# Giving expert outputs back to tokens: eight blocks behind the gate product, or spread over the up product and the turn

## The chip, the cores and the metric

One core of a Trainium2 chip runs the kernel. The metric is the device time of one execution in microseconds. Before the change it is 901.77 us, the median of three runs (901.22 to 902.71).

## What is computed

One decoder layer over 256 tokens with 2048 features in float32: an input projection, 16 heads of attention of two kinds, an output projection, and then a mixture of 16 experts with two of them for each token. The change is in the experts. Cut to that, the reference is

```python
hid = jax.nn.silu(jnp.einsum('td,edf->tef', t, w_gate)) * jnp.einsum('td,edf->tef', t, w_up)
y = jnp.einsum('tef,efd->td', hid * combine[:, :, None], w_down)
return y.reshape(B, S, D)
```

with 512 hidden features for each expert. `combine` is zero for 14 of a token's 16 experts, and the router writes the other two weights. So each expert's three matrices (12 MB in all) have to be read, for the few tokens that chose it.

## The kernel before, in words

The attention part comes first and stays as it is; the experts take the second half of the time. They are done in eight pairs. In a pair, each expert has 64 slots, and the two experts' 128 slots lie side by side. All engines run the same list of pairs, and what orders them is semaphores alone: every engine has its own queue, written out by hand in `layer`, and it stops where a `wait_ge` isn't met yet.

TensorE's part of a pair is `pair` in the block of TensorE:

- **Gather** (L1319). The tokens' rows times `pickD`, a matrix of ones that picks the tokens of each slot, makes the slots' inputs, in four groups in banks 6, 7, 4 and 5. DVE moves each group into `xeT` (L1012).
- **Gate and up** (L1342). Two products over 2048 features, into bank 0 and bank 1, of four steps each. A step is eight matmuls in the program, four for each expert. An expert has 64 columns of the array, so two experts' matmuls run side by side. A float32 matmul of the program stands as two instructions in the trace, hence 16 for a step and 64 for a product. Gather groups 1 to 3 stand between the gate's first steps. ACT makes `sg`, the silu of the gate (L629).
- **Giving back** (L1297 and L1298, `scatter`). The product of the pair before, `y_hi` plus `y_lo`, goes back to its tokens by a product with `pickT`, in eight blocks of 128 tokens and 512 features. Each block is two matmuls over the whole array. DVE adds it to `y_sum` (L1025). It stands after the gate, ahead of the up product, and its banks are 7 and 6 in turn, so that block n waits for the add of block n - 2 (`scat_moved`).
- **pickW's transposes** (L1357). `pickW` has the weights of the slots; turned, in bank 2, it becomes `pickT` and `slot_weight` (L1027, L1028).
- **The turn** (L1362). DVE makes `hid` as soon as the up product is there (L1032), TensorE transposes it into bank 6, and ACT copies it to `hidT` (L631).
- **Down** (L1372). Four steps over the hidden features, each with four column blocks in banks 2 to 5. ACT moves them to `y_hi` (L639) and DVE makes `y_lo` (L1038); the next pair gives them back.

The core of TensorE's part around the change:

```python
if m == 0 and not at_once:
    for n in range(8):
        cb, half = divmod(n, HALF)
        if n >= 2:
            pe.wait_ge(scat_moved, SCATTERS * q + n - 1)
        scatter(bank[7 - n % 2][:, :], half, cb)
```

Pair 0 gives nothing back, as there is no pair before it (`at_once`). After the last pair eight more blocks are given back in a loop of its own, which the change leaves alone.

SyncE issues the weights' loads (L412, L419): 24 loads of 1 MB for a pair, in the order of use, into a ring of 16 places. A load is issued when the steps that used its place are done (`moe_used`). TensorE waits for a load in `landed`. The last two loads of a pair are cut into halves.

Of the kernel before, what the change touches and what calls it, by code (L numbers as in the profile page):

```python
# [28 lines left out]
P = 128  # L29
T = 256  # L30
# [103 lines left out]
def layer(nc, x_in, xT_in, small_in, w_in, w_out, w_gate, w_up, w_down, g_final, out):  # L134
    ctx = ExitStack()
    with ctx:
# [97 lines left out]
        less = sb("less", [P, HALF, NG + NE])  # L234
        sb("rest_of_by_token", [P, 2 * 512 - T - 2 * (160 + NE + 2 * (NE + 2) + NG + NE)])
        lf = sb("lf", [P, HALF, 16])
# [77 lines left out]
        OUT_ORDER = [(kind, cb, 2 * kind + j) for kind in range(2) for cb in range(4) for j in range(2)]  # L314
        GATHER_BANKS = (6, 7, 4, 5)
        LAST_BANKS = (0, 1, 6, 7)
        XT_BANK = {0: 4, 1: 6, 2: 6, 3: 0}
# [161 lines left out]
        def _(act):  # L479
# [145 lines left out]
            def pair(q, first=False):  # L625
# [4 lines left out]
                act.wait_ge(hidT_full, q + 1)  # L630
                nc.scalar.activation(hidT[:, :, :].rearrange("p k s -> p (k s)"), bank[6][:, :],  # L631
                                     ACT.Copy).then_inc(hidT_moved, 1)
# [82 lines left out]
        def _(dve):  # L715
# [290 lines left out]

            def pair(q, i, first=False):

# [8 lines left out]
                dve.wait_ge(wt_full, FREE + q)  # L1017
                pick(pickW, i, pickW_ready)
                if not first:
                    dve.wait_ge(y_begun, HALF)  # L1020
                    for n in range(8):
                        cb, h = divmod(n, HALF)
                        dve.wait_ge(scat_full, SCATTERS * q + n + 1)
                        part = y_sum[:, h, cb * 512:(cb + 1) * 512]
                        nc.vector.tensor_tensor(part, part, bank[7 - n % 2][:, :], ALU.add).then_inc(scat_moved, 1)  # L1025
                dve.wait_ge(wt_full, FREE + q + 1)
                nc.vector.tensor_scalar(pickT[:, :], bank[2][:, 0:T], 0.0, None, ALU.not_equal).then_inc(wt_moved, 1)  # L1027
                nc.vector.tensor_reduce(slot_weight[:, :], bank[2][:, 0:T], AX.X, ALU.add).then_inc(wt_moved, 1)  # L1028
                dve.wait_ge(gate_read, FREE + q + 1)
                dve.wait_ge(wt_moved, 2 * q + 2)  # L1030
                dve.wait_ge(moe_used, base + 16)
                nc.vector.scalar_tensor_tensor(out=hid[:, :], in0=sg[:, :], scalar=slot_weight[:, :],  # L1032
                                               in1=bank[1][:, :], op0=ALU.mult, op1=ALU.mult).then_inc(hid_ready, 1)
                pick(pickD, i + 1, pickD_ready)
                for cb in range(4):
# [8 lines left out]

            pair(0, 0, True)
            with dve.Fori(1, PAIRS) as i:
                pair(i, i)
            next_window(0)
            dve.wait_ge(pass_ready, 1)
            passes = dve.value_load(n_pass[0:1, 0:1], min_val=1, max_val=T // CAP)  # L1050
            with dve.If(passes > 1):
                with dve.Fori(1, passes) as p:
                    with dve.Fori(0, PAIRS) as i:
                        pair(p * PAIRS + i, i)
                    next_window(p)
# [31 lines left out]
        def _(pe):  # L1087
# [205 lines left out]

            def scatter(dst, half, cb):

                tokens, cols = pickT[:, half * P:(half + 1) * P], slice(cb * 512, (cb + 1) * 512)
                nc.tensor.matmul(dst, tokens, y_hi[:, cols], start=True, stop=False)  # L1297
                nc.tensor.matmul(dst, tokens, y_lo[:, cols], start=False, stop=True).then_inc(scat_full, 1)  # L1298

            def pair(body, u, first=False):  # L1300
# [22 lines left out]


                gather(0)
                for m in range(2):
                    for j in range(KD // KPS):
# [11 lines left out]
                        for k in range(KPS):  # L1339
                            kd = KPS * j + k  # L1340
                            for e in range(2):
# [4 lines left out]
                                if k == KPS - 1:  # L1346
                                    last.then_inc(moe_used, 1)
                    if m == 0 and not at_once:
                        for n in range(8):
                            cb, half = divmod(n, HALF)  # L1350
                            if n >= 2:
                                pe.wait_ge(scat_moved, SCATTERS * q + n - 1)
                            scatter(bank[7 - n % 2][:, :], half, cb)
                    if m == 0:
# [6 lines left out]
                for k in range(KF):  # L1361
                    last = nc.tensor.transpose(bank[6][:, k * P:(k + 1) * P], hid[:, k * P:(k + 1) * P], ident)  # L1362
                last.then_inc(hidT_full, 1)
                pe.wait_ge(hidT_moved, q + 1)
                pe.wait_ge(wt_moved, 2 * q + 2)
                for k in range(KF):
                    s = [landed(2 * (2 * KD // KPS + k) + e) for e in range(2)]
                    for cb in range(4):
                        for e in range(2):
                            if k == KF - 1 and cb == 2:  # L1370
                                pe.wait_ge(late_in[e], 16 * (q + 1))
                            last = nc.tensor.matmul(bank[2 + cb][e * CAP:(e + 1) * CAP, :],  # L1372
                                                    hidT[:, k, e * CAP:(e + 1) * CAP],
                                                    s[e][:, cb * 512:(cb + 1) * 512],
                                                    start=(k == 0), stop=(k == KF - 1))
                            if cb == 3:
                                last.then_inc(moe_used, 1)
# [43 lines left out]
```

## Time and profile before

| | us |
|---|---|
| median of three runs | 901.77 |
| lowest, highest | 901.22, 902.71 |
| the profiled execution's own time | 900.66 |
| its span | 898.9 |
| PE busy in the span | 848.8 (94%) |
| DVE, ACT busy | 363.8 (40%), 257.0 (29%) |
| DMA, mean over the span | 313 GB/s |

The profile is of one execution; its span is 1.8 us shorter than its own time, which starts before the first and ends after the last instruction. A busy PE is not PE at its peak, and ends of matmuls are modelled. An average over the span mixes the attention part and the experts, so stages are read on their own. In the chain of waits each piece was released by the one ahead of it, and "issue" is time in which the engine waited for nothing that the profile shows. The time that an engine waits for a load stands nowhere in a busy share: a load's issue (on SP) and the median time to its landing are two different views. The row of SP shows the issue alone.

### The profile page before, as it was taken

To read this page: it belongs to the slowest core of one execution; us is meant where nothing else is said; L and a number is where in the kernel's file an instruction comes from. 1 tells how busy PE (TensorE), PEld (TensorE's weight loads), DVE (VectorE), ACT (ScalarE), POOL (GpSimd) and SP (SyncE) were. 2 spreads that over 40 slices of the span, in tenths; PEclk is the share of its full clock that TensorE was granted. 3 is DMA by queue.
4 is the path that set the end of the run, shared out by engine and by line. 5 is a ranking of instruction groups with operands and counts; after the bars stand their busy time and mean duration, and the time that the engine had idled before them with its cause. 6 is when DMAs were issued, how large, how long until landed. Compare 5 with 4: busy or idle time off the path is not lost.

```text
span 898.9 us, 11251 instructions
## 1 busy us (share of the span) xinstructions
PE 848.8 (94%) x4130; PEld 528.0 (59%) x4130; DVE 363.8 (40%) x624; ACT 257.0 (29%) x400; POOL 40.8 (5%) x42
## 2 busy tenths in 40 slices
PE   6999999999999999995999999999999999989993
PEld 4788888888888888873435344353443533535431
DVE  6364664555565476645112313022221231231306
ACT  6564554554564364532004010010100101001004
POOL 1102130021002000000000000000000000000000
PEclk9999999999999999997999999999999999999997
DMA  9986656547546677764999999999999999999962
GB/s 333 385 278 187 203 174 217 179 140 240 178 143 188 228 285 280 281 231 191 337 418 388 363 424 418 419 422 419 422 421 420 421 421 421 423 419 422 422 262 94
DMA packets 67647, 281.25 MB, mean 313 GB/s; under 512 B 4736, under 2 KB 4896, under 8 KB 44960
## 3 DMA queue, kind: packets, MB, share of 16 engines
q1 hardware_dynamic: 66400, 276.61, 79.6%
q0 software_dynamic: 1216, 4.24, 1.6%
q8 instruction: 19, 0.31, 0.1%
q14 instruction: 12, 0.10, 0.0%
HBM read 278.69 MB, written 2.14 MB: 312 GB/s over the span
## 4 chain that ended last, share of the span: by engine, by line
PE 91%; DVE 4%; issue 1%; ACT 1%; DMA 1%; DVEq 0%; SPq 0%; ACTq 0%
PE bank L1342 25%; PE bank L1095 13%; PE bank L1097 13%; PE bank L1096 13%; PE bank L1372 12%; PE bank L1319 7%; PE bank L1297 2%; DVE y_sum L1025 2%; PE bank L1144 1%; PE bank L1298 1%; PE bank L1176 1%; PE bank L1153 1%; DMA ring<-in_w_in 1%; DVE hid L1032 1%; PE bank L1362 1%
## 5 line engine op out<-in xcount | busy, mean ns | idle before, releaser
L741 DVE TENSOR_TENSOR w_lo<-ring,w_hi 128x1024 fp32r<-128x1024 f32 x128 | 164.0, 1286 | 117.5 <-ACT w_hi L499 117.1
L499 ACT ACTIVATE w_hi<-ring 128x1024 fp32r<-128x1024 f32 x128 | 133.7, 1058 | 116.9 <-PE bank L1097 107.4
L1095 PE MATMUL bank<-w_hi,hT_hi 128*128 128x512 f32 x384 | 153.3, 399 | 5.4 <-DVE w_lo L741 5.4
L1097 PE MATMUL bank<-w_hi,hT_lo 128*128 128x512 f32 x384 | 150.5, 392 | 0.0
L1096 PE MATMUL bank<-w_lo,hT_hi 128*128 128x512 f32 x384 | 150.5, 392 | 0.0
L1095 PEld LDWEIGHTS bank<-w_hi,hT_hi 128*128 128x128 f32 x384 | 72.7, 189 | 21.5 <-issue 7.1
L1342 PE MATMUL bank<-ring,xeT 128*64 128x512 f32 x384 | 85.1, 595 | 0.0
L1097 PEld LDWEIGHTS bank<-w_hi,hT_lo 128*128 128x128 f32 x384 | 72.6, 189 | 15.6
L1096 PEld LDWEIGHTS bank<-w_lo,hT_hi 128*128 128x128 f32 x384 | 72.8, 189 | 14.6
L1319 PEld LDWEIGHTS bank<-pickD,x 128*128 128x128 f32 x512 | 60.6, 196 | 20.4 <-issue 18.7
L1319 PE MATMUL bank<-pickD,x 128*128 128x128 f32 x512 | 65.2, 284 | 1.7 <-DVE pickD L988 1.7
L1038 DVE TENSOR_TENSOR y_lo<-bank,y_hi 128x512 fp32r<-128x512 f32 x32 | 22.1, 691 | 105.7 <-ACT y_hi L639 105.6
L1012 DVE TENSOR_TENSOR xeT<-bank,small 128x512 f32<-128x512 f32 x32 | 22.1, 691 | 94.2 <-PE bank L1319 94.2
L1342 PE MATMUL bank<-early_a,xeT 128*64 128x512 f32 x256 | 56.7, 594 | 0.9 <-DVE xeT L1012 0.9
L1342 PE MATMUL bank<-extra,xeT 128*64 128x512 f32 x256 | 57.3, 596 | 0.0
L1342 PEld LDWEIGHTS bank<-ring,xeT 128*64 128x64 f32 x384 | 26.7, 137 | 50.8 <-issue 49.9
L1025 DVE TENSOR_TENSOR y_sum<-y_sum,bank 128x512 f32<-128x512 f32 x56 | 36.1, 685 | 47.4 <-PE bank L1298 47.4
L629 ACT ACTIVATE sg<-bank 128x512 f32<-128x512 f32 x8 | 4.8, 598 | 168.0 <-PE bank L1342 168.0
L1095 PE MATMUL bank<-w_hi,oT_hi 128*128 128x512 f32 x128 | 51.0, 399 | 0.3 <-DVE x L868 0.3
L631 ACT ACTIVATE hidT<-bank 128x512 f32<-128x512 f32 x8 | 4.8, 597 | 160.4 <-PE bank L1362 160.4
L1097 PE MATMUL bank<-w_hi,oT_lo 128*128 128x512 f32 x128 | 49.9, 390 | 0.0
L1096 PE MATMUL bank<-w_lo,oT_hi 128*128 128x512 f32 x128 | 49.8, 389 | 0.0
(186 smaller groups left out, 807.5 us busy)
## 6 DMA issues: line engine op xcount, KB each, us to landing
ring<-in_w_in SPq DMA_DIRECT2D x47, 1024.0 KB, 5.2
ring<-in_w_gate SPq DMA_DIRECT2D x26, 1024.0 KB, 13.3
ring<-in_w_up SPq DMA_DIRECT2D x22, 1024.0 KB, 16.8
extra<-in_w_up SPq DMA_DIRECT2D x20, 1024.0 KB, 14.8
ring<-in_w_out SPq DMA_DIRECT2D x16, 1024.0 KB, 5.2
early_a<-in_w_gate SPq DMA_DIRECT2D x16, 1024.0 KB, 12.9
early_a<-in_w_up SPq DMA_DIRECT2D x16, 1024.0 KB, 18.6
ring<-in_w_down SPq DMA_DIRECT2D x16, 1024.0 KB, 16.1
```

The lines of the kernel that those rows point to most:

```text
L499: nc.scalar.activation(w_hi[:, n % SPLITS, :], ring[:, at, cols], ACT.Copy).then_inc(halves_hi, 1)
L741: ins = nc.vector.tensor_tensor(w_lo[:, n % SPLITS, :], ring[:, at, cols], w_hi[:, n % SPLITS, :].bitcast(F32), ALU.subtract)
L1012: nc.vector.tensor_tensor(xeT[:, 4 * c:4 * c + 4, :], bank[GATHER_BANKS[c]][:, :].rearrange("p (k s) -> p k s", k=4), gT[:, 2 * KD + 4 * c ...
L1025: nc.vector.tensor_tensor(part, part, bank[7 - n % 2][:, :], ALU.add).then_inc(scat_moved, 1)
L1038: nc.vector.tensor_tensor(y_lo[:, cols], bank[2 + cb][:, :], y_hi[:, cols].bitcast(F32), ALU.subtract).then_inc(y_moved_dve, 1)
L1095: nc.tensor.matmul(dst, hi, rhs_of(rhs[0]), start=first, stop=False)
L1096: nc.tensor.matmul(dst, hi, rhs_of(rhs[1]), start=False, stop=False)
L1097: return nc.tensor.matmul(dst, lo, rhs_of(rhs[0]), start=False, stop=last)
L1297: nc.tensor.matmul(dst, tokens, y_hi[:, cols], start=True, stop=False)
L1319: last = nc.tensor.matmul(bank[GATHER_BANKS[c]][:, k * P:(k + 1) * P], x_rows(half, kd), pickD[:, half, :], start=(half == 0), stop=(half ...
L1342: last = nc.tensor.matmul(bank[m][e * CAP:(e + 1) * CAP, :], xeT[:, kd, e * CAP:(e + 1) * CAP], s[e][:, k * 512:(k + 1) * 512], start=(kd ...
L1372: last = nc.tensor.matmul(bank[2 + cb][e * CAP:(e + 1) * CAP, :], hidT[:, k, e * CAP:(e + 1) * CAP], s[e][:, cb * 512:(cb + 1) * 512], sta ...
```

## The change

Blocks are given back at other places, over four banks (4, 5, 6, 7) in place of two. On TensorE block 0 stands behind the first step of the up product, block 1 behind the second, blocks 2 and 3 behind the third, 4 and 5 behind the fourth; blocks 6 and 7 stand behind the transposes of `hid`. Block n, from 4 on, waits for the add of block n - 4. The transposes of `hid` go to bank 0. Three places wait anew: gather 0 for all adds of the pair before, down's first third column block for two more adds, and (through its place in DVE's queue) `hid` for the first four adds. On DVE, `pickT` and `slot_weight` are now made ahead of the adds; as the blocks of the pair before are still to be given back by then, `pickT` has two buffers, and DVE's loop body holds two pairs. The new buffer lies in room that was a filler, so nothing else moves.

```diff
+        pickT_odd = sb("pickT_odd", [P, T], F32R)
+        picksT = (pickT, pickT_odd)
...
+        SCATTER_BANKS = (4, 5, 6, 7)
...
-                nc.scalar.activation(hidT[:, :, :].rearrange("p k s -> p (k s)"), bank[6][:, :],
+                nc.scalar.activation(hidT[:, :, :].rearrange("p k s -> p (k s)"), bank[0][:, :],
                                      ACT.Copy).then_inc(hidT_moved, 1)
...
-            def pair(q, i, first=False):
+            def pair(q, i, u, first=False):
...
                 pick(pickW, i, pickW_ready)
+                dve.wait_ge(wt_full, FREE + q + 1)
+                nc.vector.tensor_scalar(picksT[u][:, :], bank[2][:, 0:T], 0.0, None,
+                                        ALU.not_equal).then_inc(wt_moved, 1)
+                nc.vector.tensor_reduce(slot_weight[:, :], bank[2][:, 0:T], AX.X, ALU.add).then_inc(wt_moved, 1)
+
+                def add(n):
+                    cb, h = divmod(n, HALF)
+                    dve.wait_ge(scat_full, SCATTERS * q + n + 1)
+                    part = y_sum[:, h, cb * 512:(cb + 1) * 512]
+                    nc.vector.tensor_tensor(part, part, bank[SCATTER_BANKS[n % 4]][:, :],
+                                            ALU.add).then_inc(scat_moved, 1)
+
                 if not first:
                     dve.wait_ge(y_begun, HALF)
-                    for n in range(8):
...
-                dve.wait_ge(wt_full, FREE + q + 1)
-                nc.vector.tensor_scalar(pickT[:, :], bank[2][:, 0:T], 0.0, None, ALU.not_equal).then_inc(wt_moved, 1)
-                nc.vector.tensor_reduce(slot_weight[:, :], bank[2][:, 0:T], AX.X, ALU.add).then_inc(wt_moved, 1)
+                    for n in range(4):
+                        add(n)
...
                                                in1=bank[1][:, :], op0=ALU.mult, op1=ALU.mult).then_inc(hid_ready, 1)
+                if not first:
+                    for n in range(4, 8):
+                        add(n)
                 pick(pickD, i + 1, pickD_ready)
...
+                def give_back(n):
+
+                    cb, half = divmod(n, HALF)
+                    if n >= 4:
+                        pe.wait_ge(scat_moved, SCATTERS * q + n - 3)
+                    scatter(bank[SCATTER_BANKS[n % 4]][:, :], half, cb, 1 - u)
+
+                if not at_once:
+                    pe.wait_ge(scat_moved, SCATTERS * q)
                 gather(0)
...
-                    if m == 0 and not at_once:
-                        for n in range(8):
...
+                        if m == 1 and not at_once:
+                            for n in ((0,), (1,), (2, 3), (4, 5))[j]:
+                                give_back(n)
...
-                    last = nc.tensor.transpose(bank[6][:, k * P:(k + 1) * P], hid[:, k * P:(k + 1) * P], ident)
+                    last = nc.tensor.transpose(bank[0][:, k * P:(k + 1) * P], hid[:, k * P:(k + 1) * P], ident)
                 last.then_inc(hidT_full, 1)
+                if not at_once:
+                    give_back(6)
+                    give_back(7)
...
                     for cb in range(4):
+                        if k == 0 and cb == 2:
+                            pe.wait_ge(scat_moved, SCATTERS * q + 6)
```

What stands in a row is shown at three places. The first is TensorE before the change, in pair 1, from the last two of the eight blocks through the up product and the transposes of `hid` (L1362) into the down product; `early`, `extra` and `ring` are places of the ring of weights.

```order
L1297 MATMUL bank7<-y_hi,pickT 128x512
L1298 MATMUL bank7<-y_lo,pickT 128x512
L1297 MATMUL bank6<-y_hi,pickT 128x512
L1298 MATMUL bank6<-y_lo,pickT 128x512
L1357 MATMUL bank2<-small,pickW 128x128 x2
L1342 MATMUL bank1<-extra,xeT 64x512 x16
L1342 MATMUL bank1<-early_a,xeT 64x512 x16
L1362 MATMUL bank6<-small,hid 128x128 x4
L1372 MATMUL bank2<-early_b,hidT 64x512 x2
L1372 MATMUL bank3<-early_b,hidT 64x512 x2
```

The up product is one run of 32 matmuls in the program, and the turn has its four transposes alone.

The second place is TensorE with the change, in the same pair: from the transposes of `pickW` (now L1378) through the first three steps of the up product (now L1366). Blocks are L1312 and L1313.

```order
L1378 MATMUL bank2<-small,pickW 128x128 x2
L1366 MATMUL bank1<-extra,xeT 64x512 x8
L1312 MATMUL bank4<-y_hi,pickT 128x512
L1313 MATMUL bank4<-y_lo,pickT 128x512
L1366 MATMUL bank1<-extra,xeT 64x512 x8
L1312 MATMUL bank5<-y_hi,pickT 128x512
L1313 MATMUL bank5<-y_lo,pickT 128x512
L1366 MATMUL bank1<-early_a,xeT 64x512 x8
L1312 MATMUL bank6<-y_hi,pickT 128x512
L1313 MATMUL bank6<-y_lo,pickT 128x512
L1312 MATMUL bank7<-y_hi,pickT 128x512
L1313 MATMUL bank7<-y_lo,pickT 128x512
```

The blocks have moved from ahead of the transposes of `pickW` to between the steps of eight, in four banks in turn. The next rows of the same queue are the fourth step and the turn, into the down product (now L1398):

```order
L1366 MATMUL bank1<-early_a,xeT 64x512 x8
L1312 MATMUL bank4<-y_hi,pickT 128x512
L1313 MATMUL bank4<-y_lo,pickT 128x512
L1312 MATMUL bank5<-y_hi,pickT 128x512
L1313 MATMUL bank5<-y_lo,pickT 128x512
L1383 MATMUL bank0<-small,hid 128x128 x4
L1312 MATMUL bank6<-y_hi,pickT 128x512
L1313 MATMUL bank6<-y_lo,pickT 128x512
L1312 MATMUL bank7<-y_hi,pickT 128x512
L1313 MATMUL bank7<-y_lo,pickT 128x512
L1398 MATMUL bank2<-early_b,hidT 64x512 x2
L1398 MATMUL bank3<-early_b,hidT 64x512 x2
```

Two blocks now stand ahead of the transposes of `hid` (L1383) and two behind them, and the transposes write bank 0.

The third place is DVE's queue. Before the change, in the loop over pairs, from the sixth add to `hid` (REGISTER_ALU and ISA rows compute what the next row waits for or where its operand lies):

```order
L1025 TENSOR_TENSOR y_sum<-y_sum,bank6 128x512
L1023 REGISTER_ALU
L1025 TENSOR_TENSOR y_sum<-y_sum,bank7 128x512
L1023 REGISTER_ALU
L1025 TENSOR_TENSOR y_sum<-y_sum,bank6 128x512
L1026 REGISTER_ALU
L1027 TENSOR_SCALAR pickT<-bank2 128x256
L1028 TENSOR_REDUCE slot_weight<-bank2 128x1
L1030 REGISTER_ALU
L1031 ISA
L1032 SCALAR_TENSOR_TENSOR hid<-sg,slot_weight,bank1 128x512
```

With the change, in pair 1, from `pickT_odd` on:

```order
L1023 TENSOR_SCALAR pickT_odd<-bank2 128x256
L1025 TENSOR_REDUCE slot_weight<-bank2 128x1
L1031 TENSOR_TENSOR y_sum<-y_sum,bank4 128x512
L1031 TENSOR_TENSOR y_sum<-y_sum,bank5 128x512
L1031 TENSOR_TENSOR y_sum<-y_sum,bank6 128x512
L1031 TENSOR_TENSOR y_sum<-y_sum,bank7 128x512
L1041 SCALAR_TENSOR_TENSOR hid<-sg,slot_weight,bank1 128x512
L1031 TENSOR_TENSOR y_sum<-y_sum,bank4 128x512
L1031 TENSOR_TENSOR y_sum<-y_sum,bank5 128x512
L1031 TENSOR_TENSOR y_sum<-y_sum,bank6 128x512
L1031 TENSOR_TENSOR y_sum<-y_sum,bank7 128x512
L991 TENSOR_SCALAR pickD<-small,pos,rs 128x64 x4
```

`pickT` and `slot_weight` have moved ahead of all adds, and `hid` from behind the eighth add to behind the fourth.

## Rows read from the trace of the kernel before

**Rows 1.** The page's forty slices: DMA's busy share in tenths, and GB/s.

```profile
DMA  9986656547546677764999999999999999999962
GB/s 333 385 278 187 203 174 217 179 140 240 178 143 188 228 285 280 281 231 191 337 418 388 363 424 418 419 422 419 422 421 420 421 421 421 423 419 422 422 262 94
```

**Rows 2.** Busy time by stretch, two pairs: length, engines, PEclk, DMA share, GB/s.

```profile
651.10:709.30 58.20, 55.77 (x281) 24.76 (x280) 13.87 (x27) 3.58 (x6) 0.00 (x0) 1.00 1.01 421
709.30:767.50 58.20, 55.78 (x281) 24.79 (x280) 13.88 (x27) 3.58 (x6) 0.00 (x0) 1.00 1.01 420
```

**Rows 3.** Chain of waits through one pair: start us, us, what.

```profile
656.74 3.58 PE bank L1342 x16
660.33 1.98 PE bank L1319 x16
662.31 7.02 PE bank L1342 x32
669.33 0.43 PE bank L1297
669.75 0.25 PE bank L1298
...
670.02 0.70 DVE y_sum L1025
...
674.89 0.23 PE bank L1298
675.12 0.22 PE bank L1357 x2
675.34 13.94 PE bank L1342 x64
...
689.30 0.76 DVE hid L1032
...
690.10 0.67 PE bank L1362 x4
...
690.79 0.61 ACT hidT L631
691.40 0.24 issue
691.64 13.95 PE bank L1372 x64
705.59 3.77 PE bank L1319 x32
```

**Rows 4.** Waits of TensorE's weight loads: us in total, times, longest.

```profile
PEld bank L1297 <- DVE y_sum L1025: 20.3, 42, 0.8
```

**Rows 5.** DMA issues at 666.42 and at 840.99: line, KB, us to landing.

```profile
early_a<-in_w_down SPq DMA_DIRECT2D x1, 1024.0 KB, 16.8
...
ring<-in_w_down SPq DMA_DIRECT2D x1, 1024.0 KB, 21.6
```

**Rows 6.** Timeline of SP, three issues: start us, us, what.

```profile
504.73 0.34 SPq L412 DMA_DIRECT2D extra<-in_w_gate  x1
...
666.42 0.33 SPq L412 DMA_DIRECT2D early_a<-in_w_down  x1
...
840.99 0.33 SPq L412 DMA_DIRECT2D ring<-in_w_down  x1
```

**Rows 7.** Chain of waits, last pair's down product.

```profile
866.23 13.97 PE bank L1372 x64
```

**Rows 8.** DMA from 534.7 to 868: packets, MB, mean rate.

```profile
DMA packets 20929, 139.90 MB, mean 420 GB/s; under 512 B 2321, under 2 KB 2321, under 8 KB 5393
```

**Rows 9.** Busy time by stretch: ahead of the experts, and in pair 1.

```profile
413.00:422.40 9.40, 5.13 (x22) 4.84 (x22) 6.19 (x35) 1.52 (x2) 0.00 (x0) 0.55 0.41 170
...
494.70:508.70 14.00, 13.33 (x58) 5.42 (x58) 5.82 (x10) 0.60 (x1) 0.00 (x0) 1.00 0.90 327
501.30:506.70 5.40, 5.40 (x28) 1.87 (x26) 0.83 (x3) 0.00 (x0) 0.00 (x0) 1.00 0.78 253
```

More of the change, by code:

```diff
@@ L234, in layer @@
         less = sb("less", [P, HALF, NG + NE])
-        sb("rest_of_by_token", [P, 2 * 512 - T - 2 * (160 + NE + 2 * (NE + 2) + NG + NE)])
+        pickT_odd = sb("pickT_odd", [P, T], F32R)
+        sb("rest_of_by_token", [P, 2 * 512 - 2 * T - 2 * (160 + NE + 2 * (NE + 2) + NG + NE)])
+        picksT = (pickT, pickT_odd)
         lf = sb("lf", [P, HALF, 16])
@@ L1018, in pair @@
                 pick(pickW, i, pickW_ready)
+                dve.wait_ge(wt_full, FREE + q + 1)
[8 more added lines that the diff above has]
+                                            ALU.add).then_inc(scat_moved, 1)
                 if not first:
                     dve.wait_ge(y_begun, HALF)
-                    for n in range(8):
[L1022 to L1025, printed above, removed]
-                dve.wait_ge(wt_full, FREE + q + 1)
-                nc.vector.tensor_scalar(pickT[:, :], bank[2][:, 0:T], 0.0, None, ALU.not_equal).then_inc(wt_moved, 1)
-                nc.vector.tensor_reduce(slot_weight[:, :], bank[2][:, 0:T], AX.X, ALU.add).then_inc(wt_moved, 1)
+                    for n in range(4):
+                        add(n)
                 dve.wait_ge(gate_read, FREE + q + 1)
@@ L1043, in next_window @@
                 dve.wait_ge(window_ready, p + 1)
-            pair(0, 0, True)
-            with dve.Fori(1, PAIRS) as i:
-                pair(i, i)
+            pair(0, 0, 0, True)
+            pair(1, 1, 1)
+            with dve.Fori(1, PAIRS // 2) as body:
+                for u in range(2):
+                    pair(body * 2 + u, body * 2 + u, u)
             next_window(0)
@@ L1052, in _ @@
                 with dve.Fori(1, passes) as p:
-                    with dve.Fori(0, PAIRS) as i:
-                        pair(p * PAIRS + i, i)
+                    with dve.Fori(0, PAIRS // 2) as body:
+                        for u in range(2):
+                            pair(p * PAIRS + body * 2 + u, body * 2 + u, u)
                     next_window(p)
@@ L1291, in _, with scatter @@
                              skip_group_check=True).then_inc(routed_pe, 1)
-            def scatter(dst, half, cb):
-                tokens, cols = pickT[:, half * P:(half + 1) * P], slice(cb * 512, (cb + 1) * 512)
+            def scatter(dst, half, cb, u=1):
+                tokens, cols = picksT[u][:, half * P:(half + 1) * P], slice(cb * 512, (cb + 1) * 512)
                 nc.tensor.matmul(dst, tokens, y_hi[:, cols], start=True, stop=False)
@@ L1347, in pair @@
                                     last.then_inc(moe_used, 1)
-                    if m == 0 and not at_once:
-                        for n in range(8):
[L1350 to L1353, printed above, removed]
+                        if m == 1 and not at_once:
+                            for n in ((0,), (1,), (2, 3), (4, 5))[j]:
+                                give_back(n)
                     if m == 0:
```

## The prediction

> **What bounds the kernel now.** The forty slices came first [rows 1]: from the second half of the span on, DMA moves some 420 GB/s in nearly every slice while TensorE is busy too, so two things may set the end there. The table by stretch tells them apart [rows 2]: one pair of experts takes 58.20 us, DMA runs at 420 to 421 GB/s with a share over 1.00, and the granted clock stays full (1.00, 2.4 GHz). The chain of waits through one pair [rows 3] goes through TensorE and names no load; its only breaks are DVE and ACT hand-offs. So TensorE sets the end today, and the break that the change is about costs it 42 waits, 20.3 us in all [rows 4]: six a pair in seven pairs, as the first pair gives nothing back.
>
> How near the loads are is read from issues and landings [rows 5, 6]. The second load for the third down step was issued at 666.42 in one pair and landed 16.8 later, at 683.2; three pairs on it is 840.99 + 21.6 = 862.6. That is 179.4 for three pairs, 59.8 each, against 58.2 for TensorE: the loads fall behind by 1.6 us a pair. They are used at the middle of the down product: 691.64 + 13.95/2 = 698.6 [rows 3], and in the last pair 866.23 + 13.97/2 = 873.2 [rows 7]. The lead has shrunk from 15.4 to 10.6 us and never quite runs out. That 59.8 is DMA's own pace: 139.90 MB moved in the 333.3 us of that stretch [rows 8], 420 GB/s, which gives 59.9 us for a pair's 24 loads of 1.049 MB (25.17 MB). The time to landing grew by 4.8 us because more loads queue, and they come no slower.
>
> **The change, part by part, on TensorE.** From gate's end at 669.33 to up's start at 675.34 it now spends 6.01 us [rows 3]: eight blocks and the two transposes of pickW, with DVE's 0.70 in the path at every second block.
>
> *The price of an insertion.* Up and down products use half the columns of the array, two experts side by side; a block uses all of it. Gathers already stand between gate products in the same way: 32 of their matmuls take 3.77 and 16 take 1.98 [rows 3], so 16 cost 1.79 and a run has 0.19 on top; 32 instructions of a product take 7.02 and 16 take 3.58, so a run of those has 0.14 on top. Going out and back costs 0.33 us. The Trainium skill (TensorEngine Tiling (Array Packing), Key Properties) says that changing the tiling mode drains TensorE, which speaks against spreading blocks out. The trace agrees that a switch isn't free; were it free, a pair would save 3.7 us instead of what follows.
>
> *A block* is two matmuls; the last one that waits for nothing ends 0.23 after the one before it [rows 3], so a block is 0.47, taking 0.235 for each.
>
> *Gate to up* keeps the transposes: 0.22 + 0.33 = 0.55.
>
> *Inside up* blocks 0, 1 and the two of 2 and 3 make three insertions: 4 x 0.47 + 3 x 0.33 = 2.87. Nothing waits: all four banks are free, as the new wait ahead of gather 0 asks for adds that DVE ended during the down product before.
>
> *Around the turn.* Blocks 4 and 5 stand after up, where TensorE waits for hid anyway, from 689.28 to 690.10, 0.82 us [rows 3]. They need 0.19 + 0.94 = 1.13, so up to 0.3 sticks out; a matmul's modelled end lies after the next one's start, so I take 0.1. Their banks were freed by adds 0 and 1, several us before. Blocks 6 and 7 (0.94 + 0.14) lie beside ACT's copy, from 690.77 to 691.64, 0.87 us: 0 to 0.2, again 0.1. The copy reads bank 0 instead of 6, at the same size.
>
> *Sum:* 0.55 + 2.87 + 0.2 = 3.62 instead of 6.01: **2.39 us a pair, 16.7 in seven** (14.6 with both turns at their upper bound, 18.1 at zero).
>
> **DVE and ACT.** Adds are the same in number and length. hid now stands behind add 3, whose block is given back a quarter of the up product (3.5 us) ahead of up's end: covered. Adds 4 and 5 follow hid; down's third block column, which overwrites bank 4, asks for them. hid ends at 690.06 by the rows (0.04 ahead of the transposes), two adds at 0.70 make it 691.5, and that column comes 2/16 of 13.95 us after down's start, at 693.4: 1.9 to spare. Behind them wait adds 6 and 7, the four pickD operations and y_lo, all with the rest of the down product, some 12 us, to be done in; gather 0 is who waits for them. If the cover of 1.9 were gone, each us of it would be paid seven times. ACT's y_hi now asks for block 7, given back before down starts. pickT gets a second buffer because it is now written before the blocks of the pair before have read theirs; that costs nothing on any engine. DVE's loop holds two pairs, in a stretch where it is busy 14 of 58 us [rows 2].
>
> **The loads.** Nothing is issued more or less; SP's queue only sees its releases earlier. All seven savings stand ahead of the last pair's third down step, so TensorE would be there 16.7 us earlier, and its load has 10.6 to give. From there to the end nothing is changed. Restarting after a wait costs 0.24 as after the hidT wait [rows 3]; I take 0.2.
>
> What the loads themselves gain: they run at DMA's pace except early, where they wait for room. From 494.7 to 508.7 DMA moved 327 GB/s instead of 420 [rows 9], 3.1 us of its time unused; that and zero are the bounds. The first issue held up by an up product came at 504.73 [rows 6]; it now comes 6.01 - 0.55 = 5.46 earlier, so its data fills the stretch 501.3 to 506.7, at 253 GB/s [rows 9]: 5.4 x (1 - 253/420) = 2.2 us. I take 2.0.
>
> So the gain is 10.6 - 0.2 + 2.0 = **12.4 us, set by the loads and not by the 16.7**; some 4 us of the gain turns into waits for weights in the last pairs. The profiled execution's own time is 900.66; 888.3 after. That execution is 1.1 under the median of the runs (901.77), so the forecast is **889.4**.
>
> **Rivals.**
> - *The loads can go faster* (chance 0.08). If pace followed demand, TensorE would bring its full 16.7: 885.1. For it: no load is waited for today. Against it: time to landing grows pair by pair [rows 5], which only a server at its limit does. By the Trainium skill (DMA: Bandwidth & Descriptors, Specifications) the fabric carries up to 435 GB/s, an estimate of 57.9 us a pair, with which this rival would hold. The trace shows 420 and 59.8, and the measurement decides.
> - *Dearer insertions* (0.07). The gathers' 0.33 comes from matmuls with 128 columns of output; blocks have 512. The loads stay the bound until a pair saves under 1.8 us, that is until an insertion costs 0.48. At 0.70, four of them leave 2.39 - 4 x 0.37 = 0.9, 6.4 us in all: 895.4.
> - *The clock* (0.03). Where TensorE had stood idle before the experts, the granted clock was near its lower level, 0.55 over 9.4 us [rows 9]. If waits for weights do the same in the last pair, up to 4.7 us go: 894.1. Against it: the waits are spread, about 1 us each.
> - *It doesn't do what it says* (0.03): a hand-off as long as the old ones stays, at bank 4 or ahead of hid, and nothing is gained: 901.8.
> - *Slower* (0.03): one mechanism, the switch between half and full array inside up. It decides from 0.33 + 2.39/4 = 0.93 us an insertion; at 1.2 a pair loses 1.1, 7.6 in all: 909.4. Against it: the gathers' rows, nearly a third of that.
>
> **How the numbers follow.** My forecast has 0.76. Its own bounds (0 and 3.1 for the loads' early stretch) give 888.3 to 891.4, and half a per cent of DMA's pace over 330 us adds 1.6 either side. The range 885.0 to 893.0 takes in that and the faster rival, and leaves out the others, 0.16. About 0.2%, 1.8 us, is what a measurement of this kernel can tell from no change. Faster by more: 0.76 + 0.08 + 0.07 + 0.03 = 0.94; within: 0.03; slower: 0.03.
>
> **What would show it.** Right: no wait of the blocks' loads for y_sum; up steps of 16 instructions with single blocks between; a pair of some 55.8 us in the middle; PE waiting for SP's loads in the last one or two pairs, first at the third down step; DMA at 420 GB/s right through. Wrong: a middle pair still at 58 us (insertions or hand-offs), or no wait for loads at the end with a time near 885, or landings further apart than 59.8 us a pair.

## The result, and the profile after

The changed kernel takes 890.09 us, the median of four runs (888.15 to 890.85); the kernel before took 901.5 beside it. The ratio is 0.9868, with a 95% interval of 0.9852 to 0.9883; by these medians it is 11.4 us faster. The profiled execution takes 888.15, with a span of 886.4, against 900.66 before, so 12.5 us less.

First the forty slices of the page of the changed kernel, DMA's busy share in tenths and its GB/s:

```profile
DMA  9985657457455587757699999999999999999993
GB/s 333 385 292 177 200 176 232 155 176 237 143 165 188 182 319 273 294 194 281 233 425 393 389 423 420 418 420 420 421 421 419 422 421 419 421 421 420 421 418 122
```

DMA keeps the pace that it had [rows 1], and holds it longer: the slice ahead of the last one has 418 GB/s, where it had 262. The table by stretch has the rows that answer to [rows 2] (length, then busy time of PE, PEld, DVE, ACT, POOL, then PEclk, DMA share, GB/s): a middle pair, and the last two.

```profile
587.20:642.60 55.40, 55.40 (x279) 24.15 (x278) 13.96 (x27) 3.58 (x6) 0.00 (x0) 1.00 1.01 420
...
753.60:811.50 57.90, 56.04 (x279) 24.79 (x278) 13.96 (x27) 3.59 (x6) 0.00 (x0) 1.00 1.02 421
811.50:867.50 56.00, 52.39 (x247) 21.53 (x246) 11.95 (x25) 2.98 (x5) 0.00 (x0) 1.00 0.98 406
```

A middle pair takes some 55.5 us, and TensorE is busy for all of it. In the last two pairs it isn't: 1.9 and 3.6 us are idle. The chain of waits through a middle pair answers to [rows 3] (start us, us, what):

```profile
605.38 0.37 PE bank L1378 x2
605.75 3.58 PE bank L1366 x16
609.33 0.43 PE bank L1312
609.76 0.23 PE bank L1313
609.98 3.58 PE bank L1366 x16
613.57 0.43 PE bank L1312
613.99 0.23 PE bank L1313
614.23 3.58 PE bank L1366 x16
...
618.94 3.58 PE bank L1366 x16
622.52 0.43 PE bank L1312
...
623.65 0.44 PE bank L1383 x4
624.09 0.23 PE bank L1312
...
625.02 13.90 PE bank L1398 x64
```

No piece of DVE or ACT is left in it: the three adds at 0.70, hid at 0.76 and the hidT copy at 0.61 have all gone from the path. Gate to up takes 0.37 us instead of 6.01. From up's start to its last step's end it is 622.52 - 605.75 = 16.77 instead of 13.94, so four blocks and three insertions cost 2.83. From there to the down product it is 2.50 instead of 2.36. Together 5.64 - 2.83 - 0.14 = **2.67 us a pair**, 18.7 in seven.

The waits of TensorE between 420 and 870 us (us in total, times, longest) have no line for the blocks' adds, where there were 42 waits [rows 4]. There are waits for weights in their place:

```profile
PE bank L1398 <- DMA ring<-in_w_down: 1.5, 2, 1.3
PE bank L1398 <- DMA early_a<-in_w_down: 1.3, 1, 1.3
PE bank L1366 <- DMA extra<-in_w_up: 1.3, 2, 0.7
...
PE bank L1366 <- DMA early_a<-in_w_up: 0.8, 2, 0.7
PE bank L1366 <- DMA ring<-in_w_up: 0.2, 1, 0.2
PE bank L1398 <- DMA extra<-in_w_down: 0.2, 1, 0.2
```

That is 5.3 us. The end of the chain shows the same thing:

```profile
802.71 27.86 DMA extra<-in_w_up
...
830.70 3.14 PE bank L1366 x13
833.84 26.56 DMA ring<-in_w_down
860.40 0.14 issue
860.54 7.11 PE bank L1398 x32
```

The load for the last third down step lands at 860.4, and TensorE starts that step 0.14 us behind it. Before the change it landed at 862.6 and waited 10.6 us to be used. So 18.7 us were taken off TensorE's work, and the loads let through some 12.

### The profile page after: what moved, and what is told of

It reads as the page before. It is cut to its first block, busy times and chain, and to the rows that moved or that the text cites. A ratio compares the mean times of both kernels' runs of the same rounds, so it can differ in the third digit from the quotient of the medians.

```text
span 886.4 us, 11221 instructions
## 1 busy us (share of the span) xinstructions
PE 847.1 (96%) x4130; PEld 525.0 (59%) x4130; DVE 364.2 (41%) x624; ACT 256.9 (29%) x400; POOL 40.5 (5%) x42
## 4 chain that ended last, share of the span: by engine, by line
PE 85%; DMA 7%; SPq 3%; DVE 2%; issue 1%; ACT 1%; DVEq 0%; ACTq 0%
PE bank L1366 22%; PE bank L1110 13%; PE bank L1112 13%; PE bank L1111 13%; PE bank L1398 10%; PE bank L1334 6%; DMA extra<-in_w_up 3%; DMA ring<-in_w_down 3%; SPq L415 2%; PE bank L1312 1%; PE bank L1159 1%; PE bank L1313 1%; SPq L422 1%; PE bank L1191 1%; PE bank L1168 1%
## 5 line engine op out<-in xcount | busy, mean ns | idle before, releaser
L1366 PE MATMUL bank<-ring,xeT 128*64 128x512 f32 x384 | 86.5, 597 | 0.3 <-DMA ring<-in_w_up 0.2
L1334 PEld LDWEIGHTS bank<-pickD,x 128*128 128x128 f32 x512 | 60.4, 195 | 20.4 <-issue 18.7
L1366 PE MATMUL bank<-early_a,xeT 128*64 128x512 f32 x256 | 57.8, 597 | 1.7 <-DVE xeT L1015 0.9
L1366 PE MATMUL bank<-extra,xeT 128*64 128x512 f32 x256 | 58.2, 597 | 1.3 <-DMA extra<-in_w_up 1.3
L1366 PEld LDWEIGHTS bank<-ring,xeT 128*64 128x64 f32 x384 | 26.4, 137 | 49.1 <-issue 48.1
L642 ACT ACTIVATE y_hi<-bank 128x512 fp32r<-128x512 f32 x32 | 19.1, 597 | 103.4 <-PE bank L1398 103.4
```

The lines of the kernel that those rows point to most:

```text
L642: nc.scalar.activation(y_hi[:, cb * 512:(cb + 1) * 512], bank[2 + cb][:, :], ACT.Copy).then_inc(y_moved_act, 1)
L1334: last = nc.tensor.matmul(bank[GATHER_BANKS[c]][:, k * P:(k + 1) * P], x_rows(half, kd), pickD[:, half, :], start=(half == 0), stop=(half ...
L1366: last = nc.tensor.matmul(bank[m][e * CAP:(e + 1) * CAP, :], xeT[:, kd, e * CAP:(e + 1) * CAP], s[e][:, k * 512:(k + 1) * 512], start=(kd ...
```

## The experiments

Each set ran beside the kernel before, on one chip; the sets are on different chips. Times are medians, with the lowest and highest behind them.

### Which resource sets the end

The first two kernels load only half of each gate slot from the third pair on and compute with what the other half held before; every transfer keeps its place in the queue. The edit is the same in the kernel before and in the changed one:

```diff
+                    if not first and j_in_pair < 2 * KD // KPS:
+                        dst, src = dst[:, 0:HALF_SLOT], src[:, 0:HALF_SLOT]
```

> The kernel before, with the gate weights of pairs 2 to 7 loaded by half: each of those eight loads of a pair brings 512 KB in place of 1024 KB, and the other half of its place keeps older weights (so the gate product of these pairs is of other numbers, in the same shapes and times). 24 MB of 201 MB are not moved. Theory (TensorE sets the end before the change, and the loads only after it): no change, 901.5 us within 1.8, though a pair's loads now need 50 us in place of 59.8. Rival (moving weights slows the engines themselves): some us faster, by as much as the changed kernel with the same edit.

> The changed kernel with the same edit: gate weights of pairs 2 to 7 by half. Theory (the loads' pace bounds the changed kernel at 890.1): with 50 us of loads a pair TensorE never waits for them, a pair stays at 55.5 us to the end, and the whole saving of 7 x 2.67 = 18.7 us comes through: 882.8, between 881.5 and 884.5. Rival (the loads are a bystander, and the last pairs are long for another reason): 890, as the changed kernel.

Measured: 901.76 us (900.12 to 903.18) for the kernel before with lighter loads, ratio 1.0004 [0.9992, 1.0016]: no change. For the changed kernel it was 882.0 (881.53 to 883.82), ratio 0.978 [0.9762, 0.9798], 8 us under the changed kernel itself. In the first, by stretch, DMA has a seventh less to do and the pair is as long as in [rows 2]. In the second, TensorE is busy all through the pair that had 1.9 us idle above:

```profile
651.10:709.30 58.20, 55.77 (x282) 24.79 (x280) 13.89 (x28) 3.58 (x6) 0.00 (x0) 1.00 0.93 361
```

```profile
753.60:811.50 57.90, 57.90 (x302) 26.33 (x302) 14.66 (x29) 3.58 (x6) 0.00 (x0) 1.00 0.94 380
```

So loads did not set the end before and do now: with room in DMA, the change is worth 901.76 - 882.0 = 19.8 us, against the 18.7 that the chain of waits gives.

The other side of the same question: the first two pairs' last two loads are cut into halves so that the first half of the weights can be used early. Here they stay whole.

```diff
-                if j_in_pair < SLOTS_PAIR - 1:
+                if first and j_in_pair == SLOTS_PAIR - 1:
+                    moe_load(j - 1, pair, j_in_pair - 1, first)
+                if first or j_in_pair < SLOTS_PAIR - 1:
...
-                            if k == KF - 1 and cb == 2:
-                                pe.wait_ge(late_in[e], 16 * (q + 1))
+                            if k == KF - 1 and cb == 2 and not first:
+                                pe.wait_ge(late_in[e], 16 * (q - 1))
```

> The changed kernel with the two last loads of the first two pairs taken whole (1 MB each) instead of in halves behind one another; nothing else moves. In the trace of the changed kernel those halves land at 502.9, 504.2, 505.5 and 506.8 us, and the transfers run below their later pace until there. Theory (the end is set by the loads, and a piece that takes less of the early stretch brings it forward one for one): some 1.2 us earlier, 888 to 889.7 us as the median against 889.5 to 890.5 of the control. Rival (halves cost no transfer time, or what they cost is given back): within 0.3 us of the control.

> The changed kernel once more, on the chip of the three runs beside it, as their control. Theory and rivals alike: 888.2 to 890.9 us, as before, with a mean granted clock of 0.985 to 0.99.

Measured: 887.39 us (886.68 to 889.13), against 889.44 (888.86 to 889.97) for the control, so 2.05 less, where 1.2 was expected. The stretch in which the halves moved, of the control and then of this kernel:

```profile
494.70:508.70 14.00, 14.00 (x62) 4.64 (x58) 2.40 (x5) 0.60 (x1) 0.00 (x0) 1.00 0.98 376
```

```profile
494.70:508.70 14.00, 14.00 (x64) 4.40 (x60) 2.13 (x4) 0.60 (x1) 0.00 (x0) 1.00 1.00 418
```

DMA was busy either way; in whole pieces it moved 42 GB/s more for 14 us, 0.59 MB, which is 1.4 us at 420 GB/s. An edit some 380 us ahead of the end, which takes no work from TensorE, brings the end forward, as it should if the loads bind right through. The gain is small and the two sets overlap: three of the five executions took 886.68 to 887.39, less than any of the control; the other two, 888.93 and 889.13, have a mean clock of 0.983, which none of the control has. The profiled one is of these: its first pair's long gather (32 instructions in a run) begins at 427.96 us, 1.5 us later than the control's at 426.42, and it still ends 0.4 us earlier. The other 0.6 us of the 2.05 was not traced. This is the fastest of the kernels here that compute the layer.

### Which part of the change does it

Four banks alone, with the eight blocks left between gate and up (DVE adds from the same four banks):

```diff
+        SCATTER_BANKS = (7, 6, 5, 4)
...
-                            if n >= 2:
-                                pe.wait_ge(scat_moved, SCATTERS * q + n - 1)
-                            scatter(bank[7 - n % 2][:, :], half, cb)
+                            if n >= 4:
+                                pe.wait_ge(scat_moved, SCATTERS * q + n - 3)
+                            scatter(bank[SCATTER_BANKS[n % 4]][:, :], half, cb)
...
+                        if k == 0 and cb == 2:
+                            pe.wait_ge(scat_moved, SCATTERS * (q + 1) if not at_once else SCATTERS)
```

> One part alone: the kernel before with four banks (7, 6, 5, 4) in place of two for the blocks given back, all eight still in a row ahead of the up product, DVE's order as before. Theory: block 7 waits for add 3 in place of add 5, so the stretch from gate to up falls from 6.0 to some 4.3 us by the rows (blocks at 0.47, adds at 0.70); 1.65 us a pair, 11.6 in seven, which is just about what the loads let through (11 to 12.4): 890 to 892. Rival (it is the spreading that pays, as eight blocks in a row stay bound by DVE's adds): under 0.6 us a pair, 897 or more.

Measured: 899.1 us, from 889.59 to 900.34, ratio 0.9927 [0.9886, 0.9968]. The expectation missed, and the spread is the clue. Three of its seven executions took 889.6 to 891.9 us with a mean granted clock of 0.983 or 0.987; four took 899.1 to 900.3 with 0.971 to 0.975. The profiled one is of the second kind. Its turn and down product, from the chain of waits:

```profile
629.55 0.76 DVE hid L1033
...
630.35 0.67 PE bank L1363 x4
...
631.05 0.61 ACT hidT L632
631.65 0.24 issue
631.89 15.65 PE bank L1375 x64
```

The pause is as long as before the change [rows 3], 2.37 us with the transposes in it. The down product behind it takes 15.65 us instead of 13.95, and the table by stretch says why:

```profile
629.50:631.90 2.40, 0.67 (x6) 0.46 (x6) 1.64 (x5) 0.60 (x1) 0.00 (x0) 1.00 1.00 415
631.90:633.90 2.00, 2.00 (x6) 0.78 (x8) 0.00 (x0) 0.00 (x0) 0.00 (x0) 0.54 1.03 430
633.90:635.90 2.00, 2.00 (x8) 0.74 (x6) 0.00 (x0) 0.00 (x0) 0.00 (x0) 0.61 1.01 422
```

Behind the pause the granted clock fell towards its lower level of 1.2 GHz for 4 us, and in this execution so it did in every pair from the third on, six times. The gain of four banks, three adds less in the path, was given back: 1.7 us a pair.

Is it the pause? In the next kernel blocks 6 and 7 stand at the turn as in the change, but blocks 0 to 5 stay in one run between gate and up, and none is among the up steps.

```diff
-                        if m == 1 and not at_once:
-                            for n in ((0,), (1,), (2, 3), (4, 5))[j]:
-                                give_back(n)
                     if m == 0:
+                        for n in () if at_once else range(6):
+                            give_back(n)
```

(DVE adds 0 to 5 ahead of hid instead of 0 to 3, and ahead of its work on pickW.)

> The changed kernel with its four banks, but blocks 0 to 5 in one run between the gate and the up steps, as before the change, and only 6 and 7 at the turn; none among the up steps. Beside the kernel with four banks alone it differs in the two blocks that cover the turn. From that kernel's rows: eight blocks in a row without a wait saved 1.82 us a pair; two fewer there save 0.94 more; the turn gets 0.14 longer: 2.6 us a pair, 18 in seven, more than the 12 that the loads allow. Theory (the 899 us of four banks alone came from the clock that falls behind the uncovered turn, and two blocks there keep TensorE busy, so that it stays up): 888.5 to 891 us in all runs, granted clock 0.985 to 0.99, no row below 1.00 behind the turn in the middle pairs. Rival (the run of blocks itself, or the missing waits, lets the clock fall): some or all runs at 896 to 901 with a clock near 0.971, lower rows again behind the turn. Second rival (switching inside the up steps is what the change's gain came from): 895 or more at a clock of 0.987.

Measured: 889.24 us (888.06 to 892.37), ratio 0.9875 [0.9855, 0.9894], clock 0.985 to 0.99 in all six executions. Its chain of waits:

```profile
587.72 3.58 PE bank L1365 x16
...
623.04 0.76 DVE hid L1040
...
623.85 0.66 PE bank L1381 x4
624.51 0.23 PE bank L1311
...
625.44 13.90 PE bank L1396 x64
639.34 3.77 PE bank L1333 x32
643.11 2.29 PE bank L1365 x9
```

The down product is back at 13.90. The pair is 643.11 - 587.72 = 55.39 us, as short as the change's 55.5. The pairs tell this better than the times, as the loads' pace holds both times at 889 to 890 us. So spreading blocks over the up product, the visible half of the change, is worth nothing by itself: six blocks in a run on four banks do as well.

The opposite, all eight among the up steps and none at the turn (DVE adds all of them ahead of hid):

```diff
-                            for n in ((0,), (1,), (2, 3), (4, 5))[j]:
+                            for n in ((0, 1, 2), (3, 4, 5), (6, 7), ())[j]:
                                 give_back(n)
...
-                if not at_once:
-                    give_back(6)
-                    give_back(7)
```

> The changed kernel with all eight blocks among the up steps (three behind the first, three behind the second, two behind the third) and none at the turn of the product, which is then uncovered for some 2.4 us as it was before the change. From the rows of the changed kernel: gate to up still 0.37 us instead of 6.01; up 13.94 us plus eight blocks of 0.47 plus three insertions of 0.28, so 18.5; the turn 2.36. That saves 6.01 - 0.37 - 4.6 = 1.04 us a pair, 7.3 in seven, less than the 12 that the loads allow. Theory A (the cover of the turn is worth what the blocks would take elsewhere, and the clock does not mind the pause): 893 to 895 us, granted clock 0.985 to 0.99, TensorE without waits for loads until the last pair. Theory B (a pause of 2.4 us behind a long stretch without any pause lets the clock fall to its lower level, as the profile of the kernel with four banks alone shows behind each of its turns, 15.65 us of down steps instead of 13.93): runs in which that happens lose 1.7 us a pair, 12 in seven, and come at 904 to 907 us with a mean clock near 0.971; others at 893 to 895. Rival: the turn's cover is worth nothing since the loads bind anyway: 889 to 891.

Measured: 898.08 us (896.35 to 898.35), ratio 0.9959 [0.9943, 0.9974]. The rival (889 to 891) is out: leaving the turn open costs 8.6 us. Theory A is right in kind and 3 us off in size. The pair starts at 593.01 and the next at 650.32, 57.31 us by its chain, which saves 0.89 us and not 1.04: the up product with its blocks is 611.52 to 630.23, 18.71 us, so an insertion is (18.71 - 13.94 - 8 x 0.47)/3 = 0.34 and not 0.28. And in the profiled execution the clock fell behind one of the pauses, in the seventh pair:

```profile
804.00:806.00 2.00, 1.47 (x6) 0.70 (x8) 0.00 (x0) 0.29 (x1) 0.00 (x0) 0.79 1.06 426
806.00:808.00 2.00, 2.00 (x6) 0.61 (x4) 0.00 (x0) 0.00 (x0) 0.00 (x0) 0.50 1.04 426
```

That is 1.7 us; it fell there once and not in each pair, so theory B is half right. Another 1.7 us was lost ahead of the experts: the first pair's long gather begins at 427.76 us, and at 426.06 in the profiled execution of the kernel before. Seven pairs at 0.89 are 6.2 us; less these two it is 2.8, and between the two profiled executions it was 2.5 (900.66 and 898.12).

Last of these, the changed kernel on two banks only:

```diff
-        SCATTER_BANKS = (4, 5, 6, 7)
+        SCATTER_BANKS = (6, 7, 6, 7)
...
-                    if n >= 4:
-                        pe.wait_ge(scat_moved, SCATTERS * q + n - 3)
+                    if n >= 2:
+                        pe.wait_ge(scat_moved, SCATTERS * q + n - 1)
```

> The other part alone: the changed kernel with two banks (6 and 7 in turn) in place of four, so that block n waits for add n - 2; places and DVE's order as changed. Theory: between steps every wait is long over; at the turn blocks 6 and 7 wait for adds 4 and 5, which stand behind hid, and cost up to 0.9 us a pair, so a pair takes 55.5 to 56.4 and saves at least 1.8, 12.4 in seven: still the loads' pace, 890.1 within 1.5. Rival (the banks carry the gain): 895 or more.

Measured: 890.18 us (888.58 to 890.36), ratio 0.9868 [0.9847, 0.9888], the same as with four. Its middle pair is a little longer, 55.76 us (584.04 to 639.80 from gather to gather) against 55.47 (583.39 to 638.86) with four banks, and the loads' pace hides the 0.29. So banks and spreading take away the same wait, and either makes the other nearly unnecessary. Spreading gives most of its gain back without the cover at the turn; four banks alone did so in the executions in which the clock fell.

### The clock behind the turn

To test the pause without moving a block, four banks alone got four matmuls of a block's size behind the turn's transposes, into a bank that nothing reads:

```diff
+                if not at_once:
+                    pe.wait_ge(scat_moved, SCATTERS * (q + 1))
+                    for n in range(4):
+                        nc.tensor.matmul(bank[7][:, :], pickT[:, 0:P], y_hi[:, 0:512], start=(n == 0), stop=(n == 3))
                 pe.wait_ge(hidT_moved, q + 1)
```

> The kernel with four banks alone, and behind the turn's transposes four matmuls of a block's size into a bank that nothing reads, so that TensorE works while ScalarE moves the turned product (0.61 us) where it stood idle. This work is of no use and is added to the path: four such matmuls take 0.43 + 0.24 + 0.23 + 0.23 = 1.13 us in the rows of the changed kernel, the wait that they cover was 0.85, so the turn gets some 0.3 us longer. Theory (the 899 us of four banks alone is its gain of 1.82 us a pair, given back by a clock that falls behind the pause at the turn): the clock stays up, the down steps take 13.95 us instead of 15.65, and seven pairs save 7 x (1.82 - 0.3) = 10.6 us: 889.5 to 892 us, clock 0.983 to 0.99 in every run. Rival (something else in the run of eight blocks lets the clock fall): most runs at 899 to 902 with a clock near 0.971.

> The kernel with four banks alone once more, beside the one whose turn is filled, on the same chip. Theory: two kinds of runs again, some at 889 to 892 us with a mean clock of 0.983 to 0.987 and others at 899 to 901 with 0.971 to 0.975, and no run with a clock near 0.971 that is under 898. Rival (the first set was a matter of that chip): all runs in one kind.

Measured: 890.07 us (889.13 to 890.33) with the filled turn and 890.84 (890.72 to 891.13) without. No execution of either has a mean clock under 0.984, so this set says nothing on the cause; four banks alone kept its clock in the middle pairs, with the same pause (the profiled execution fell once, behind the last pair's turn at 854 us), and its profiled pair is 56.36 us (589.29 to 645.65 by its chain): 1.84 less than before. That is what four banks are worth at full clock. Both went to a further chip:

> The kernel with four banks alone a third time, beside the one with the filled turn. Its first set had three runs at 889.6 to 891.9 us and four at 899.1 to 900.3, its second set four at 890.7 to 891.1. Either: all at 889.5 to 892 with a clock of 0.983 or more, which leaves open what lets the clock fall; or some at 899 to 901 with a clock of 0.971 to 0.975, which makes the filled turn beside it the test.

> The filled turn a second time. Theory (only the uncovered pause at the turn lets the clock fall): 889 to 891 us in every run, clock 0.985 or more, also where four banks alone beside it shows runs near 0.971. Rival (something else does): runs at 899 to 902 with a clock near 0.971, if four banks alone has them.

Measured: four banks alone 890.72, from 889.44 to 899.92: two of six executions at 898.5 and 899.9 with a clock of 0.975 and 0.971, the others at 889.4 to 891.2. With the filled turn 890.99 (888.25 to 891.72), clock 0.985 to 0.989 in all four. The tables by stretch of the two profiled executions, four banks alone first:

```profile
655.50:713.70 58.20, 56.45 (x282) 25.84 (x281) 13.60 (x27) 3.58 (x6) 0.00 (x0) 0.97 1.01 421
```

```profile
655.50:713.70 58.20, 57.32 (x294) 26.26 (x291) 13.60 (x27) 3.59 (x6) 0.00 (x0) 1.00 1.01 421
```

Over three chips four banks alone had a mean clock of 0.975 or less in 6 of 17 executions; with the filled turn it had none in 8. With the six executions that have two blocks there, all at 0.985 or more, this speaks for the pause as the cause.

One thing differs between the profiled executions before the experts begin. From 422 to 426 us, four banks alone on the second chip and on the third, then the filled turn on the third:

```profile
422.00:426.00 4.00, 3.54 (x16) 1.06 (x16) 0.40 (x1) 0.00 (x0) 0.00 (x0) 1.00 0.00 0
```

```profile
422.00:426.00 4.00, 4.00 (x10) 1.20 (x12) 0.00 (x0) 0.00 (x0) 0.00 (x0) 0.50 0.00 0
422.00:426.00 4.00, 3.76 (x10) 1.24 (x12) 0.19 (x1) 0.00 (x0) 0.00 (x0) 0.50 0.00 0
```

Behind the idle time that the prediction's rival of the clock names [rows 9], the clock came back later in the last two, and the first pair's long gather begins at 428.01 and 428.02 us instead of 426.04. These two are the nearest that the record has to a test: one chip, one start to 0.01 us, one work but for the filling, and the open turn fell behind six turns, the filled one behind none. Over all kernels with an open turn, the profiled executions that began at 426.1 or before fell in no middle pair (the kernel before, the same with lighter loads, four banks alone on the second chip), and those that began at 427.7 or later fell (four banks alone twice, once the kernel with no block at the turn). With the turn covered three began at 427.8 or later (the changed kernel with lighter loads, the one with whole first loads, the filled turn on the third chip), and none fell in a middle pair. So some 2 of the 9 us between the two groups are the later start, and the rest is the turns.

It is not proof: these are few executions, and a late start is not enough by itself. Four banks alone has executions at 891.2 and 891.9 with a mean clock of 0.983, as the late start alone leaves it elsewhere; the kernel before, with the same pause in every pair, has such ones too, and none under 0.983. What decides whether a pause of 2.4 us lets the clock fall was not found.

## Why the prediction was right, and where it was not

- **TensorE set the end before, the loads do after.** Right. Lighter loads left the kernel before at a ratio of 1.0004 and took 8 us off the changed one. The rival of faster loads is out: DMA stayed at 420 to 421 GB/s. The 435 GB/s of the Trainium skill (DMA: Bandwidth & Descriptors, Specifications) was reached in no pair.
- **The saving of 2.39 us a pair** was mis-sized: 2.67. Gate to up is 0.37, not 0.55, since I charged a whole insertion to two transposes; the turn is 0.14 longer, not 0.2; the up part is right, 2.83 against 2.87. It cost nothing in the total, because the loads take what is over. The 20.3 us of [rows 4] was no cost of that size either: it is idle time of weight loads, which overlap the matmuls. On the path three adds stood in a pair, 7 x 3 x 0.70 = 14.7 us; the sum itself doesn't use the 20.3.
- **The price of an insertion, 0.33**, taken from gathers of another shape: (2.83 - 4 x 0.47)/3 = 0.32, and 0.34 where all eight stood among the up steps. So both rivals that rest on this price, dearer insertions and the slower one, are out. The Trainium skill (TensorEngine Tiling (Array Packing), Key Properties) has changing the mode drain TensorE. The rows agree that an insertion isn't free, at a third of a microsecond for going out and back. That a drain takes this time no row shows, and the two transposes, which use the whole array too, cost only 0.15 more between the two products (0.37) than behind a block (0.22).
- **The cap by the loads, 12.4**: the profiled execution gained 12.5, and the median came to 890.09 where 889.4 was forecast. Its terms are off by little and partly cancel: the early stretch gave 862.6 - 860.4 = 2.2, of which about 0.6 is that the experts began earlier in this execution, so 1.6 and not 2.0; restarting cost 0.14 and not 0.2. That the cap came out to 0.1 us is in part luck, as the earlier start of the experts, which the change doesn't make, stood in for what the early stretch lacked. From 501.3 to 506.7 DMA did move 421 GB/s instead of 253 [rows 9]:

```profile
501.30:506.70 5.40, 5.40 (x24) 1.50 (x20) 0.69 (x1) 0.00 (x0) 0.00 (x0) 1.00 1.02 421
```

- **"First at the third down step"** missed. The first wait for a load that TensorE's timeline names is in the seventh pair's fourth up step, and more follow in its down steps and the last pair's:

```profile
785.79 3.65 PE L1366 MATMUL bank<-ring,xeT 128*64 128x512 f32 x16 [0.19 <-DMA ring<-in_w_up]
```

  I had taken the lead at one place in the last pair and read the first wait from there. That place is only where all seven savings have been spent; my own numbers, 10.6 + 1.6 + 2.0 - 6 x 2.39 = -0.1 for the seventh pair's third down step, put the first wait a pair earlier, and the larger saving puts it earlier still.
- **The clock** as a rival for the changed kernel is out: 1.00 in every pair above, waits for loads included. But it was priced for the wrong place. The waits for weights are short; the pause that can cost the clock is the one at the turn, and the change happens to cover it. I counted that cover at 0.2 us of cost and never as a gain. It decides some 7 of 9 us in a kernel that has the four banks and leaves the turn open, in those executions in which the clock falls.

## What to carry to other kernels

Where two resources run within 3% of each other, work out the lead of the one behind for each pair before pricing the edit: it caps the gain, here at 12 of 19 us, and says what to shorten next. Before spreading work out, try taking only the wait away and filling the longest pause: six blocks in a run with two at the turn gave all that the spread gave. And where executions of one kernel fall into two groups, read the granted clock behind each pause before calling the median a result.

## What was unexpected of the hardware

- A pause of 2.4 us on TensorE, 0.67 of it busy, was followed by a clock of 0.54 and 0.61 for two stretches of 2 us, in some executions and not in others of the same kernel. The Trainium skill (TensorE: Matmul & The Clock Gate, What's actually happening) has activity release the throttle; the rows agree that it falls behind idle time only, but equal pauses did not cost equally.
- Once loads are behind, their time to landing stops growing, at 27.86 us in the chain above: at 2.5 us a load (1.049 MB at 420 GB/s) some 11 are under way. From there SP's issue itself is slow, while the chain names no wait for a place; from the same chain:

```profile
788.41 5.97 SPq L415
```

It costs nothing here, as DMA is at its pace.
- Loads cut into halves took longer than whole ones only early, where few loads were waiting. Of the control, by stretch, in the second pair and in the middle, both while halves were moved:

```profile
499.50:502.50 3.00, 3.00 (x16) 0.96 (x16) 0.69 (x1) 0.00 (x0) 0.00 (x0) 1.00 0.87 255
```

```profile
682.10:687.20 5.10, 5.10 (x26) 1.85 (x24) 1.11 (x5) 0.00 (x0) 0.00 (x0) 1.00 1.04 421
```

With a share of 0.87 DMA was mostly busy in the first and moved 255 GB/s; in the second it kept its full pace. The halves took 8.9 us from issue to landing in the first and 21.9 in the second, so there more loads were under way with them.
